# Moving a decoder layer's stores to GpSimd's queue, w_in's loads behind their casts, and dropping a surplus of matmuls at run ends

**Trace summary.** How to read it: one execution, slowest core, us unless ns; L and a number is a source line. 1 busy time by engine, 2 the same in 40 slices (tenths; PEclk the granted TensorE clock), 3 DMA queues, 4 the chain that set the end, 5 groups by cost and what they waited for, 6 DMA issues and landing times.

```text
span 2626.4 us, 56448 instructions; the slowest of 8 cores (2616.5 to 2626.4 us)
## 1 busy us (share of the span) xinstructions
PE 2393.1 (91%) x20428; PEld 1346.6 (51%) x20428; DVE 1302.1 (50%) x2634; ACT 1287.7 (49%) x1453; POOL 527.3 (20%) x392
## 2 busy tenths in 40 slices
PE   3678899999998899999999999999999999999896
PEld 1234455555555555555555555555555555555442
DVE  5165775674576445345445434454443344343564
ACT  1224455565565555555555555555555555554010
POOL 0021230221222130014005100500320050023054
PEclk9889999999999999999999999999999999999998
DMA  8866878879547545455553745555474455445342
GB/s 263 226 170 156 190 186 200 225 180 234 157 134 235 194 148 172 135 168 190 171 176 124 228 153 179 174 183 163 155 216 158 150 170 193 161 154 193 119 156 87
DMA packets 179781, 461.48 MB, mean 176 GB/s; under 512 B 17462, under 2 KB 54966, under 8 KB 159804
## 3 DMA queue, kind: packets, MB, share of 16 engines
q1 hardware_dynamic: 102908, 303.18, 36.1%
q10 hardware_dynamic: 73728, 135.30, 17.3%
q0 software_dynamic: 2880, 19.40, 5.0%
HBM read 431.07 MB, written 65.54 MB: 189 GB/s over the span
## 4 chain that ended last, share of the span: by engine, by line
PE 77%; DVE 9%; issue 5%; DMA 3%; ACT 3%; POOL 1%; ACTq 1%; SPq 1%; DVEq 0%; POOLq 0%
PE pst L880 22%; PE pst L759 17%; PE pst L891 11%; PE pst L740 10%; PE pst L861 4%; PE pst L811 3%; PE pst L818 2%; PE pst L839 2%; PE pst L825 2%; ACT PT L937 2%; PE pst L832 1%; PE pst L868 1%; DMA R<-w_ada 1%; DMA R<-w_in 1%; PE pst L731 1%
## 5 line engine op out<-in xcount | busy, mean ns | idle before, releaser
L937 ACT ACTIVATE PT<-pst 128x1024 bf16<-128x1024 f32 x1088 | 1050.2, 1022 | 690.2 <-PE pst L740 688.9
L880 PE MATMUL pst<-R 128*128 128x512 bf16 x2816 | 651.3, 380 | 27.3 <-DVE R L1215 15.1
L759 PE MATMUL pst<-Vr,PT 128*128 128x129 bf16 x8448 | 583.4, 222 | 6.1 <-DVE Ocp L1135 4.5
L759 PEld LDWEIGHTS pst<-Vr,PT 128*128 128x128 bf16 x8448 | 488.4, 98 | 122.8 <-issue 122.4
L880 PEld LDWEIGHTS pst<-R 128*128 128x128 bf16 x2816 | 264.5, 98 | 311.3 <-issue 40.2
L740 PE MATMUL pst<-QT,Kr 64*128 64x256 bf16 x4352 | 343.9, 274 | 26.3 <-ACT PT L937 25.0
L891 PE MATMUL pst<-R 128*128 128x512 bf16 x1408 | 326.4, 381 | 7.4 <-DMA R<-wd_b 4.9
L740 PEld LDWEIGHTS pst<-QT,Kr 64*128 64x128 bf16 x4352 | 167.7, 94 | 241.9 <-issue 222.2
L1215 DVE SCALAR_TENSOR_TENSOR R<-R,pst 128x512 f32<-128x512 f32 x176 | 120.8, 686 | 323.7 <-ACT R L998 323.6
L998 ACT ACTIVATE R<-pst 128x512 f32<-128x512 f32 x176 | 105.1, 597 | 239.6 <-PE pst L880 233.9
L1223 DVE SCALAR_TENSOR_TENSOR R<-R,pst 128x512 bf16<-128x512 f32 x176 | 121.0, 688 | 199.2 <-PE pst L880 197.4
(11 more groups left out here) (110 smaller groups left out, 2038.5 us busy)
## 6 DMA issues: line engine op xcount, KB each, us to landing
Vr<-Vs ACTq DMA_DIRECT2D x256, 260.0 KB, 4.9
Kr<-KTs ACTq DMA_DIRECT2D x256, 256.0 KB, 4.3
R<-wg_b SPq DMA_DIRECT2D x40, 1024.0 KB, 7.1
R<-wu_b SPq DMA_DIRECT2D x40, 1024.0 KB, 7.8
R<-xT SPq DMA_DIRECT2D x128, 256.0 KB, 10.3
R<-wd_b SPq DMA_DIRECT2D x32, 1024.0 KB, 8.2
R<-w_ada SPq DMA_DIRECT2D x48, 512.0 KB, 7.7
R<-wo_b SPq DMA_DIRECT2D x16, 1024.0 KB, 8.0
```

What stands on the lines that cost most here:

```text
L759: ins = e.matmul(out=Oacc(m, tb), lhsT=PT[n % 2][:, pair, m, t, tb * 128:(tb + 1) * 128], rhs=Vr[r][:, (starts[pair] + t) % 8, 0:129], sta ...
L880: ins = e.matmul(out=bk, lhsT=tile_of(wk, j, fg)[:, kc, fl * 128:(fl + 1) * 128], rhs=hT2[:, kc, :], start=(kc == 0), stop=(kc == 7))
L937: e.activation(out=dst, in_=src, func=AF.Exp, scale=0.125).then_inc(p_rdy, 1)
```

**Old kernel.**

| | before |
|---|---|
| median of 3 runs | 2633.76 us (2632.44 to 2743.88) |
| profiled execution | 2627.93 us, span 2626.4 us |
| TensorE busy | 2393.1 us (91%) |
| VectorE busy | 1302.1 us (50%) |
| ScalarE busy | 1287.7 us (49%) |
| GpSimd busy | 527.3 us (20%) |
| TensorE busy in 66 to 132 us | 41.90 us, granted clock 0.82 |
| TensorE busy in 132 to 200 us | 54.30 us, granted clock 0.87 |
| TensorE busy in 200 to 300 us | 80.60 us, granted clock 0.91 |
| TensorE busy in 500 to 700 us | 186.67 us, granted clock 1.00 |

**Computes.**

```python
h = modulate(x, sh1, sc1)
proj = h @ w_in[l]                                        # (B, S, D_IN)
q, k, v_a, z = jnp.split(proj, [D_ATTN, 2 * D_ATTN, 3 * D_ATTN], axis=-1)
...
a = diff_attention(q, k, v_a, lam)      # (softmax(q1 k1^T) - lam * softmax(q2 k2^T)) v
a = rms_norm(a, subln_g[l]) * (1.0 - lam_init)
z = jax.nn.gelu(z)
...
g_out = spatial_gating(u, vs, sgu_ln_g[l], sgu_ln_b[l], w_spatial[l], b_spatial[l])
mixed = jnp.concatenate([a.reshape(b, s, D_ATTN), g_out.reshape(b, s, D_SGU)], axis=-1)
mixed = mixed @ w_out[l]
x = layer_norm(DEEPNORM_ALPHA * x + (1.0 + g1)[:, None, :] * mixed, ln1_g[l], ln1_b[l])
h = modulate(x, sh2, sc2)
f = (jax.nn.silu(h @ w_gate[l]) * (h @ w_up[l])) @ w_down[l]
x = layer_norm(DEEPNORM_ALPHA * x + (1.0 + g2)[:, None, :] * f, ln2_g[l], ln2_b[l])
```

**Change tried.** The stores of keys ("kst"), values ("vst"), queries ("qst") and gating output ("gost") move word for word from SyncE's program to GpSimd's. In weave(), a unit that ends a run no longer brings eight matmuls' worth of filling forward. Of w_in's halves 4 to 9, SyncE issues 4 and 5 where it issued all six, and each of the others at step ("wc", s), for half s + 2. The load of a slot's queries ("ql") stands behind the last gating projection of the slot.

```diff
--- before.py
+++ after.py
@@ -215,8 +215,6 @@
     for k, unit in enumerate(units):
         out += unit
         due = total * (k + 1) / len(units)
-        if unit[-1][0] == "ep1":
-            due += 8
         while at < len(fill) and (given + cost(fill[at]) <= due or cost(fill[at]) == 0 or k == len(units) - 1):
             given += cost(fill[at])
             out.append(fill[at])
@@ -281,7 +279,7 @@
     order += [("ln2b", last, 3), ("yst", last, 3)]
     for j in range(1, NSLOT):
 
-        order.insert(max(order.index(("qst", j)), order.index(("u", FIRST[j - 1] + 2))) + 1, ("ql", j))
+        order.insert(max(order.index(("zu", j, 3)), order.index(("u", FIRST[j - 1] + 2))) + 1, ("ql", j))
     return order
 
 
@@ -624,35 +622,19 @@
                         x_load(tau + 1, kc)
                     if tau == 0 and kc == 7:
                         small_loads()
-                        for s in range(4, 10):
+                        for s in range(4, 6):
                             wi_load(s)
                         for q in range(16, 20):
                             chunk_load(q)
-                elif kind == "kst":
-                    j, t = step[1], step[2]
-                    evacuated(e, ("k", j, t, 3))
-                    pos = 2 * j + t
-                    e.dma_start(out=KTs[:, :, pos * 512:(pos + 1) * 512], in_=Kst[t][:, :, :]).then_inc(kst_d[t], 16)
-                elif kind == "vst":
-                    j, t = step[1], step[2]
-                    evacuated(e, ("v", j, t, 3))
-                    pos = 2 * j + t
-                    e.dma_start(out=Vs[:, :, 4 * pos:4 * pos + 4, :].rearrange("p h k e -> p h (k e)"),
-                                in_=Vst[t].rearrange("p h k e -> p h (k e)")).then_inc(vst_d[t], 16)
-                elif kind == "qst":
-                    j = step[1]
-                    evacuated(e, ("q", j, 3))
-                    e.dma_start(out=Qs[j], in_=Qst[:, :, :]).then_inc(qst_d, 16)
+                elif kind == "wc":
+                    if step[1] + 2 < 10:
+                        wi_load(step[1] + 2)
                 elif kind == "ql":
                     j = step[1]
                     e.wait_ge(qst_d, 16 * (j + 1))
                     if j >= 2:
                         e.wait_ge(s_rdy, 2 * FIRST[j - 1])
                     e.dma_start(out=QT[j % 2][:, :, :], in_=Qs[j]).then_inc(q_ld[j % 2], 16)
-                elif kind == "gost":
-                    j = step[1]
-                    e.wait_ge(go_rdy, 4 * (j + 1))
-                    e.dma_start(out=mixs[j, :, 4:8, :], in_=goT[:, :, :]).then_inc(gost_d, 16)
                 elif kind == "mst":
                     j, h = step[1], step[2]
                     evacuated(e, ("fin", j, h))
@@ -1265,6 +1247,25 @@
                 if kind == "cast":
                     dst, src, at, n = casts[step[1]]
                     e.dma_start(out=dst[:, at:at + n], in_=src[:, at:at + n]).then_inc(w_cast, 16)
+                elif kind == "kst":
+                    j, t = step[1], step[2]
+                    evacuated(e, ("k", j, t, 3))
+                    pos = 2 * j + t
+                    e.dma_start(out=KTs[:, :, pos * 512:(pos + 1) * 512], in_=Kst[t][:, :, :]).then_inc(kst_d[t], 16)
+                elif kind == "vst":
+                    j, t = step[1], step[2]
+                    evacuated(e, ("v", j, t, 3))
+                    pos = 2 * j + t
+                    e.dma_start(out=Vs[:, :, 4 * pos:4 * pos + 4, :].rearrange("p h k e -> p h (k e)"),
+                                in_=Vst[t].rearrange("p h k e -> p h (k e)")).then_inc(vst_d[t], 16)
+                elif kind == "qst":
+                    j = step[1]
+                    evacuated(e, ("q", j, 3))
+                    e.dma_start(out=Qs[j], in_=Qst[:, :, :]).then_inc(qst_d, 16)
+                elif kind == "gost":
+                    j = step[1]
+                    e.wait_ge(go_rdy, 4 * (j + 1))
+                    e.dma_start(out=mixs[j, :, 4:8, :], in_=goT[:, :, :]).then_inc(gost_d, 16)
                 elif kind == "zn1":
                     j, tb = step[1:]
                     e.wait_ge(z_var, 4 * j + tb + 1)
```

**Effect.** The edit saved 0.54% of the run time.

The kernel after is slightly faster: its time is 0.9946 of the time before, with a 95% interval of 0.9933 to 0.996. On the 2631.46 us that the kernel before took in this comparison that is 14.2 us less, 10.5 to 17.6 us by the interval. (Some executions of both kernels fell in a slower state, in which the cores of a die show a lower granted clock, the profile of neither; the ratio leaves them out.) The profiled execution took 2615.8 us.

The account below looks back on a forecast made before the run. TensorE, busy for 91% of the span, was taken to set the time, so only idle time could be won back. Start 11 + exponentials 10 - copy waits 6 - GpSimd 2 = 13 us less: 2619 us, between 2600 and 2637 us.

Parts of the forecast that it names:

- Start: forecast 11 us: Start of the kernel: sooner loads and stores, less what is given back, were to gain about 11 us.
- xT and w_ada would be issued 25 us sooner: SyncE's queue in the start: freed of w_in's waits for casts, it was to issue these loads some 25 us sooner.
- the stall of 12 us for VectorE: TensorE's 11.98 us wait before 119.93 us, values' evacuations behind modulations waiting for xT; it was to go.
- the price put on what w_in pays for it: Start: w_in's later halves queue behind about 4 MB more, so casts and keys' evacuations may come 3 to 6 us later.
- The first stall of 11.35 us, for ScalarE: TensorE's wait before 90.14 us, for a cast needing a half of w_in whose load is not moved; it was to stay.
- The further 4 us: Start: sooner values' store and queries' load were to remove some 4 us of the small stalls that follow.
- forecast 10 us back: Body: without the run-end surplus, 10 us of TensorE's 25.0 us of waits for ScalarE's exponentials were to come back.
- 6 us more: Body: TensorE's waits for the accumulator's copy, 4.5 us before, were to grow by 6 us with 64 run ends.
- GpSimd: forecast 2 us: Stores on GpSimd take issue time in front of its small power steps, estimated to cost 2 us of TensorE's time.

**Why the forecast total was right and its reasons half wrong.**

**The main cause.** The kernel is faster because the filling between units of attention is even. With the surplus of eight matmuls at a run's end taken away alone, the kernel took 0.9937 of the time before (0.9908 to 0.9966), as much as the whole change (0.9946). With the stores moved alone it took 0.9997, with w_in's loads moved alone 0.9991, with both but the surplus kept 0.999; all three intervals hold 1. Surpluses of 0, 8 and 16 matmuls gave 637.8, 654.2 and 671.7 us between the first scores and w_out. A unit whose filling was used up ahead runs its scores right behind its values, and they wait for the exponentials.

**Start: forecast 11 us, measured 0.8 us.** The prediction said that xT and w_ada would be issued 25 us sooner and that the stall of 12 us for VectorE would go. Both happened: xT went out at 77.13 us in place of 102.13 us, and that stall vanished from the trace. The step that failed is the price put on what w_in pays for it, 3 to 6 us. TensorE's waits for the keys' evacuations behind the casts rose from 5.0 us to 19.3 us (medians over the cores, from 60 to 150 us), so 14 us came in place of the 11 us that went (10.8 us as a median, 6.1 to 12.8 us). SyncE's queue had been held up by w_in's loads, but by that it had also kept 4 MB of later data out of the way of w_in, which was the next thing needed. The seventh half of w_in was there 13.6 us later (104.6 us and not 91.0 us): it was issued 4.5 us later, behind xT's issues, and took 14.1 us to land and not 5.4 us. With w_ada's 2 MB put behind w_in it was there at 96.7 us, the waits fell to 11.7 us and the first scores came 5.7 us sooner. The first stall of 11.35 us, for ScalarE, which the prediction took as staying, was that of the slowest core alone: the waits of this kind add up to 12.1 us there, and on the seven others to 3.0 to 5.9 us.

The further 4 us that sooner stores and loads were to bring behind that did come: from the transposes of w_spatial to the first scores it took 34.8 us before and 30.8 us after, and either move of the queues alone was enough for it (31.0 us with the stores moved, 30.7 us with w_in's loads moved). They only paid for the delay that the projections had by then, 55.0 us from the first matmul of the values to those transposes before and 58.5 us after.

The Trainium skill, "Trainium Kernel Development and Optimization", Key Constraints, says that DMAs issued from SyncE, ScalarE and GpSimd all run on the same 16 DMA engines, and that issuing from several of them saves only the sequencer's issue time. By that a move of stores to another queue frees no bandwidth, and the trace agrees: the stores of keys and those of values took 10.8 us to landing before, and 8.8 and 10.5 us after, and the kernel with that move alone took 0.9997 of the time.

**Surplus: forecast 10 us back and 6 us more, measured 16 us back.** The mechanism was named, and three sizes were off. The first is the waits for the exponentials: 10 us were forecast for the whole kernel; with the surplus taken away alone they fell by 12.4 us from the first scores to w_out (19.7 to 7.3 us) and by 8.9 us behind that, where the gain was lost again. The second is the wait for the accumulator's copy. The prediction let it grow at each of 64 run ends, by 6 us in all; it grew by 2.7 us in that stretch (4.4 to 7.1 us) and was nothing behind it, before and after. The third term was missing. Of the 16.2 us that core 1 needed less in that stretch, 5.9 us are busy time, for the same 5222 matmuls at granted clocks of 0.977 and 0.979. A broken stream costs more than the wait that a row lists: eight scores take 0.61 us in one piece, and 0.39 + 0.39 = 0.78 us of busy time in two. In the kernel with a surplus of sixteen such eight also took 0.88 us with no wait listed at all. On core 1 the listed waits in the stretch fell from 75 to 58, and 17 times 0.17 us is 2.9 us; about 1 us is an estimate for the clock (0.2% of 590 us), and the other 2 us of busy time are left open. The term itself is no accident of one run. Busy time in that stretch, multiplied by the granted clock, is 576.9 to 577.3 us in the four kernels with a surplus of eight, 571.7 to 572.0 us in the three without one, and 582.6 us with a surplus of sixteen (medians over the cores whose records are complete): some 5 us for each eight.

**Where nothing was gained.** From w_out's first matmul to w_down's last one, the kernel before took 1783.0 us and the kernel without a surplus 1785.8 us (medians over the cores). The waits for the exponentials there went from 8.9 us to 0, and those for VectorE's evacuations rose from 46.3 to 56.1 us: with the feed-forward as filling, one wait was traded for the other. The forecast of 10 us over the whole kernel took no account of the stage. The 2 us that the complete change gave back in this stage go with the surplus: in the profiles of the four kernels that have a surplus of eight the stage takes 1782.8 to 1783.3 us, in those of the three that have none 1785.1 to 1786.8 us. So an even filling seems to cost 2 to 4 us here. No run kept the surplus in this stage alone, which would test that.

**GpSimd: forecast 2 us, measured nothing.** The forecast gave no row for these 2 us, and the stores took GpSimd's time without lengthening the stretch from the first scores to w_out: the kernel with them alone took 654.4 us there, against 654.2 us before. The Trainium skill, "SBUF — State Buffer", Who interferes with whom, says that a DMA of GpSimd's queue can be held up when VectorE keeps the port that both share, since GpSimd then can't write its descriptors. No run here isolates that; the landing times above show no sign of it.

**The sum.** Forecast 11 + 10 - 6 - 2 = 13 us; measured some 14 us, made of about 1 us in the start, 16 us between the first scores and w_out, and 2 us given back. That the total was right is luck: 10 us too much were forecast in the start, and 12 us too little in the body (10 - 6 - 2 = 2 us forecast, 16 - 2 = 14 us measured).

**What to carry to other kernels.**

Where one engine's work fills the gaps of a loop that is near the limit of another engine, spread it evenly: a surplus in one place is taken from the next, and a gap without filling costs both the listed wait and the broken stream. Check it for each stage: the same evenness gained 16 us where projections were the filling and nothing where the feed-forward was. When a queue is freed of a wait that blocks it, look at what now runs ahead of the data that the blocked engine needs next; the block may have been what kept the order. And read the gain stage by stage over all the cores before believing a total that agrees.

**What the runs showed that I had not expected.**

- The costs of a surplus aren't of one kind. In the stretch filled with projections the step from 0 to 8 matmuls cost 16 us and the step from 8 to 16 cost 18 us; in the stage filled with w_out and the feed-forward the first step cost nothing, or gave 3 us, and the second cost 23 us.
- Six loads of w_in, which held SyncE for 29.71 us with waits for casts, and eight loads of xT that came 25 us late as a result, cost the kernel nothing in sum (0.9991 with only that repaired).
- The sixteen stores of keys took 8.8 us to landing from GpSimd's queue in the kernel after and 10.8 us from SyncE's in the kernel before, and 7.7 us in the kernel with the stores moved alone, with no effect on its time.
